# Page compression of the sample group inside the prompt attention's loop, and projection in half pieces

**Profiler page.** How to read it: one execution, slowest core, us unless ns; L and a number is a source line. 1 busy time by engine, 2 the same in 40 slices (tenths; PEclk the granted TensorE clock), 3 DMA queues, 4 the chain that set the end, 5 groups by cost and what they waited for, 6 DMA issues and landing times. The chain is left out here.

```text
span 3853.5 us, 63602 instructions
## 1 busy us (share of the span) xinstructions
PE 3312.4 (86%) x22223; PEld 3152.1 (82%) x22223; DVE 1386.5 (36%) x2070; ACT 1373.5 (36%) x2233; POOL 1511.1 (39%) x972
## 2 busy tenths in 40 slices
PE   6968887565578886999999998899996999999998
PEld 6957775564378885999999998888884999999998
DVE  4054442002024445543333333054345533334332
ACT  2135552010034443344343442334332344343442
POOL 3320001442322223266666664223221366666664
PEclk9878886786589998999999999999998999999999
DMA  2400001994210002144444443110111134444444
GB/s 77 139 10 1 0 1 50 301 314 127 62 39 34 33 23 83 56 138 133 135 138 147 143 153 97 51 34 33 50 45 66 62 131 133 135 141 134 139 155 129
DMA packets 161278, 373.19 MB, mean 97 GB/s; under 512 B 22506, under 2 KB 81258, under 8 KB 159548
## 3 DMA queue, kind: packets, MB, share of 16 engines
q1 hardware_dynamic: 119932, 311.00, 25.1%
q10 hardware_dynamic: 29440, 32.78, 2.6%
q0 software_dynamic: 11776, 27.80, 2.2%
HBM read 352.80 MB, written 22.89 MB: 97 GB/s over the span
## 5 line engine op out<-in xcount | busy, mean ns | idle before, releaser
L510 POOL TENSOR_TENSOR back_WL<-back_RAW,back_WH 128x1024 fp32r<-128x1024 f32 (+1 forms) x408 | 954.3, 2345 | 679.9 <-ACT back_WH L622 678.2
L560 PE MATMUL PS<-back_TH,back_WH 128*128 128x344 f32 x2112 | 677.5, 321 | 16.2 <-DVE back_TL L731 16.2
L560 PE MATMUL PS<-back_TL,back_WH 128*128 128x344 f32 x2112 | 675.5, 320 | 0.0
L560 PE MATMUL PS<-back_TH,back_WL 128*128 128x344 f32 x2112 | 675.2, 320 | 0.0
L622 ACT ACTIVATE back_WH<-back_RAW 128x1024 fp32r<-128x1024 f32 (+1 forms) x408 | 421.6, 1034 | 529.4 <-DMA back_RAW<-in_w 358.2
L560 PEld LDWEIGHTS PS<-back_TH,back_WH 128*128 128x128 f32 x2112 | 398.5, 189 | 17.9 <-issue 13.7
L560 PEld LDWEIGHTS PS<-back_TL,back_WH 128*128 128x128 f32 x2112 | 398.5, 189 | 0.0
L560 PEld LDWEIGHTS PS<-back_TH,back_WL 128*128 128x128 f32 x2112 | 398.4, 189 | 0.0
L776 DVE TENSOR_TENSOR back_HL<-back_TMP,back_HH 128x344 f32 x132 | 323.6, 2451 | 137.3 <-ACT back_HH L635 137.3
L1118 PE MATMUL PS<-layer_XH,layer_WH 128*128 128x344 f32 x960 | 329.9, 344 | 30.9 <-POOL layer_WL L1067 26.8
L560 PE MATMUL PS<-back_HH,back_WH 128*128 128x344 f32 x1056 | 338.4, 320 | 0.0
(11 more groups left out here) (391 smaller groups left out, 5892.6 us busy)
## 6 DMA issues: line engine op xcount, KB each, us to landing
back_RAW<-in_w SPq DMA_DIRECT2D x360, 512.0 KB, 3.3
layer_AR<-in_cmp POOLq DMA_DIRECT2D x192, 128.0 KB, 5.3
layer_AR<-in_cmp SPq DMA_DIRECT2D x192, 128.0 KB, 5.3
back_RAW<-in_w SPq DMA_DIRECT2D x48, 384.0 KB, 3.2
layer_AR<-in_cmp ACTq DMA_DIRECT2D x128, 128.0 KB, 4.8
layer_WR<-in_w_even SPq DMA_DIRECT2D x54, 256.0 KB, 2.7
layer_WR<-in_w_odd SPq DMA_DIRECT2D x50, 256.0 KB, 2.9
XT<-in_xT SPq DMA_DIRECT2D x4, 1032.0 KB, 8.0
```

The costliest lines, as they stand in the source:

```text
L510: pool.tensor_tensor(lo, raw, hi.bitcast(F32), ALU.subtract).then_inc(wl_ready, 1)
L560: mm = pe.matmul(m.PS[:, bank, 0:CH], wgt[:, t % RING, w], tok[:, k0 + k], start=(k0 + k + n == 0), stop=(last and n == 2 and k == kt - 1))
```

**Old kernel.**

| what | value |
|---|---|
| time, median of 3 runs | 3862.53 us |
| profiled execution, its own time | 3855.02 us |
| profiled execution, its span | 3853.5 us |
| granted TensorE clock, mean over the span | 0.916 |
| PE busy | 3312.4 us (86%) |
| DVE busy | 1386.5 us (36%) |
| ACT busy | 1373.5 us (36%) |
| POOL busy | 1511.1 us (39%) |
| GB/s of the DMA engines, mean over the span | 97 |
| GB/s, 700 to 900 us | 282 to 319 |
| waits of PE on page transfers, 670 to 914 us | 65.0 us in 13 waits |

**Task.**

```python
def compress_blocks(x, pe, w1, w2):            # x: (B, 128 blocks, 64 tokens, G=2, dh=64)
    z = (x + pe[:, None, :]).transpose(0, 1, 3, 2, 4).reshape(B, n, G, l * dh)
    return jax.nn.silu(z @ w1) @ w2            # hidden layer (4096 -> 64), silu, second layer (64 -> 64)

past = pool[i, page_table]                     # 8 x 64 pages of 128 tokens
kc = compress_blocks(blocks[:, :, :, 0], cmp_pos[0], cmp_w1[0], cmp_w2[0])
vc = compress_blocks(blocks[:, :, :, 1], cmp_pos[1], cmp_w1[1], cmp_w2[1])
s_c = q . kc * scale - slope * dist            # softmax, then top 16 blocks, then attention over them
```

```python
def step(S, inp):
    o = (q * exp(b)) @ S + a @ v               # a: the chunk's own, causal and decayed, scores
    S = exp(bl)[..., None] * S + (k * exp(bl - b)).T @ v
```

**Patch.** The phase that compressed the pages is gone; its work is spread over the loop of the prompt attention. Each of the 4 iterations takes 4 units: the first unit's hidden layer stands right behind the compressed-block scores, the others at the end of steps 9, 17 and 25, each in one accumulator and one row of 64 matmuls (128 recorded instructions); the second layer follows a step later. Silu is made of ACT's exp and four DVE instructions. Pages have one buffer of a unit in place of two, and come from SyncE and GpSimd in halves of 16, gated by the end of the unit's predecessor in the hidden layer. Buffer and weights lie where the tokens' upper and lower halves (XH, XL, 4.2 MB each) were, so these are written to DRAM from the projection phase on and read back during the window attention of the samples. The first unit's pages, the page table and the compression's weights are fetched in the preparation phase. In both linear attentions the 12 pieces of projection that stand in the chunks are placed as 24 halves of 6 matmuls, three in each chunk; the evacuation of the first accumulator third moves from chunks 0 and 4 to chunks 1 and 5.

```diff
@@ projection
+            act.wait_ge(xl_ready, KT)
+            act.dma_start(d["xl"], m.XL[:].bitcast(F32)).then_inc(m.aside, 16)
+            act.dma_start(d["xh"], m.XH[:].bitcast(F32)).then_inc(m.aside, 16)
@@ linear attention, both
-    FILL = [((0, 0), (0, 1)), ((0, 2),), ((0, 3), (0, 4)), ((0, 5),), ((1, 0), (1, 1)), ((1, 2),), ((1, 3), (1, 4)),
-            ((1, 5),)]
+    FILL = [[(c // 4, n // 2, n % 2) for n in range(c % 4 * 3, c % 4 * 3 + 3)] for c in range(QT)]
+            def piece(h, pos, j, part=None):
 
                 c, half = j // 2, j % 2
-                if c == 0:
+                if c == 0 and part != 1:
                     pe.wait_ge(wl_ready[half], h * NTL + pos + 1 + ONE)
-                if half == 0:
+                if half == 0 and part != 1:
                     pe.wait_ge(acc_read, (h * NTL + pos) * 3 + c - 1 + HEAD)
-                for k in range(KT // 2):
+                for k in range(KT // 2) if part is None else range(part * 2, part * 2 + 2):
                     x = half * (KT // 2) + k
...
             def steps(h, more):
                 for c in range(QT):
                     levels(h, c)
+                    if more:
+                        piece(h + 1, *FILL[c][0])
                     if c >= 1:
                         update(h, c - 1)
                     if c >= 2:
                         pe.wait_ge(o_read, h * (QT + 1) + c - 1 + ONE)
                     turn(p_k, KS[:, c % 2, LEVELS]).then_inc(kt_ready, 1)
-                    pieces = FILL[c] if more else ()
-                    for pos, j in pieces[0:1]:
-                        piece(h + 1, pos, j)
+                    if more:
+                        piece(h + 1, *FILL[c][1])
                     if c + 2 < QT:
                         sums(h, c + 2)
                     if c >= 1:
                         outputs(h, c - 1)
-                    for pos, j in pieces[1:]:
-                        piece(h + 1, pos, j)
+                    if more:
+                        piece(h + 1, *FILL[c][2])
                 update(h, QT - 1)
...
-                        if c % 4 == 0:
+                        if c % 4 == 1:
                             evac(h + 1, c // 4, 0)
                         elif c % 4 == 2:
@@ preparation of the attention, SyncE, then GpSimd
+            sp.wait_ge(m.aside, 32)
+            sp.dma_start(m.PTAB, d["pages"]).then_inc(m.tab_in, 16)
+            sp.dma_start(m.W1C, d["w1_c"]).then_inc(m.w1c_in, 16)
+            sp.dma_start(m.PEJ, d["pe_c"]).then_inc(m.w1c_in, 16)
+            for half in HALVES:
+                sp.dma_start(m.W2C[half], d["w2_hd"]).then_inc(m.w1c_in, 16)
+            sp.wait_ge(m.tab_in, 16)
+            fetch_pages(sp, m, d, 0, 0, UNIT // 2, m.page_sp)
             sp.dma_start(d["win_kept"], d["win_rows"][:, 1:, :]).then_inc(rows_out, 16)
             sp.wait_ge(rows_out, 16)
             sp.wait_ge(kv_out, 16)
...
+            pool.wait_ge(m.tab_in, 16)
+            fetch_pages(pool, m, d, 0, UNIT // 2, UNIT // 2, m.page_pool)
@@ attention, SyncE, GpSimd
+        BURST = {QT + 1: 1, 2 * QT + 1: 2, 3 * QT + 1: 3}
+            def fetch(r, n):
+                fetch_pages(sp, m, d, r * UNITS + n, 0, UNIT // 2, m.page_sp, (h_sum, r * UNITS + n + ONE))
+
+            with sp.Fori(0, R - 1) as r:
+                for n in range(1, UNITS + 1):
+                    fetch(r, n)
+            for n in range(1, UNITS):
+                fetch(R - 1, n)
...
+                pool.wait_ge(h_sum, r * UNITS + n + ONE)
+                pool.sem_inc(pool_go, 1)
+                fetch_pages(pool, m, d, r * UNITS + n, UNIT // 2, UNIT // 2, m.page_pool)
@@ attention, TensorE
+            pe.wait_ge(m.w1c_in, 64)
+            for j in range(32):
+                for kv, half in enumerate(HALVES):
+                    mm = pe.matmul(m.PS[half, 4 + kv, 0:1], m.W1C[:, kv, j], m.PEJ[:, kv, j:j + 1],
+                                   start=(j == 0), stop=(j == 31))
+            mm.then_inc(bias_sum, 1)
             with pe.Fori(0, R) as r:
+                def hidden(n, bank):
+                    pe.wait_ge(m.page_sp, r * (UNITS * UNIT * 8) + (n + 1) * UNIT * 8)
+                    pe.wait_ge(m.page_pool, r * (UNITS * UNIT * 8) + (n + 1) * UNIT * 8)
+                    for j in range(32):
+                        for kv, half in enumerate(HALVES):
+                            mm = pe.matmul(m.PS[half, bank, 0:P].rearrange("p (a b) -> p a b", b=4),
+                                           m.W1C[:, kv, j], m.PB[:, :, kv, j], start=(j == 0), stop=(j == 31))
+                    mm.then_inc(h_sum, 1)
+
+                def second(n, bank):
+                    u = n % 2
+                    pe.wait_ge(hs_ready, (r * UNITS + n + 1) * 2 + ONE)
+                    pe.matmul(m.PS[:, bank, 0:P], m.W2C[HALVES[0]].rearrange("p a b -> p (a b)"),
+                              m.HS[HALVES[0]].rearrange("p a b -> p (a b)"), start=True, stop=True)
+                    for g in range(G):
+                        mm = pe.matmul(m.PS[HALVES[u], bank, P + g * DH:P + (g + 1) * DH], m.HS[HALVES[1], g],
+                                       m.W2C[HALVES[1], 1], start=True, stop=True)
+                    mm.then_inc(c_sum, 1)
...
+                    if s in BURST:
+                        pe.wait_ge(hs_ready, (r * UNITS + BURST[s] + 1) * 2 + ONE)
+                    if s - 1 in BURST:
+                        pe.wait_ge(c_read, (r * UNITS + BURST[s - 1] + 1) * 2 + ONE)
...
+                hidden(0, 6)
...
+                second(0, 7)
                 for b in range(2):
...
+                        pe.wait_ge(o_added, r * NS + s - 1 + ONE)
+                        hidden(BURST[s], 6 + s % 2)
+                    if s - 1 in BURST:
+                        pe.wait_ge(o_added, r * NS + s - 1 + ONE)
+                        second(BURST[s - 1], 6 + s % 2)
@@ attention, ScalarE
+                def falling(n, bank):
+                    act.wait_ge(h_sum, r * UNITS + n + 1 + ONE)
+                    act.wait_ge(hs_ready, (r * UNITS + n) * 2 + ONE)
+                    act.activation(m.CE, m.PS[:, bank, 0:P], ACT.Exp, bias=m.BIA[:, 1:2], scale=-1.0).then_inc(e_ready, 1)
+
+                falling(0, 6)
...
+                    if s in BURST:
+                        falling(BURST[s], 6 + s % 2)
@@ attention, VectorE
+                def silu(n, bank):
+                    dve.wait_ge(e_ready, r * UNITS + n + 1 + ONE)
+                    dve.tensor_scalar(m.CE, m.CE, 1.0, None, ALU.add).then_inc(e_step, 1)
+                    dve.wait_ge(e_step, (r * UNITS + n) * 2 + 1 + ONE)
+                    dve.reciprocal(m.CE, m.CE).then_inc(e_step, 1)
+                    dve.wait_ge(e_step, (r * UNITS + n) * 2 + 2 + ONE)
+                    dve.wait_ge(c_sum, r * UNITS + n + ONE)
+                    for g in range(G):
+                        dve.scalar_tensor_tensor(out=m.HS[:, g].rearrange("p (n h) -> p n h", h=2),
+                                                 in0=m.PS[:, bank, 0:P].rearrange("p (n g h) -> p g n h", g=G, h=2)[:, g],
+                                                 scalar=m.BIA[:, 0:1],
+                                                 in1=m.CE.rearrange("p (n g h) -> p g n h", g=G, h=2)[:, g],
+                                                 op0=ALU.add, op1=ALU.mult).then_inc(hs_ready, 1)
+
+                def compressed(n, bank):
+                    u, at = n % 2, r * (UNITS // 2 * G) + n // 2 * G
+                    dve.wait_ge(c_sum, r * UNITS + n + 1 + ONE)
+                    dve.tensor_copy(m.KCSX[:, ds(at, G), u * BLK:(u + 1) * BLK],
+                                    m.PS[0:DH, bank, 0:P].rearrange("p (a b) -> p a b", b=BLK)).then_inc(c_read, 1)
+                    dve.tensor_copy(m.VCSX[HALVES[u], ds(at, G)],
+                                    m.PS[HALVES[u], bank, P:2 * P].rearrange("p (a b) -> p a b", b=DH))\
+                       .then_inc(c_read, 1)
...
+                silu(0, 6)
+                compressed(0, 7)
...
+                        silu(BURST[s], 6 + s % 2)
+                    if s - 1 in BURST:
+                        compressed(BURST[s - 1], 6 + s % 2)
@@ memory and the fetch
+HALVES = [slice(kv * DH, (kv + 1) * DH) for kv in range(2)]
+UNIT = NPG // 2
+UNITS = NB * 2 // R
...
+    m.PB = carve(nc.alloc_sbuf_tensor_at("cmp_PB", [P, UNIT * 256], F32, offset=m.at_xh), 0, (UNIT, 2, 32, 4))
+    X = nc.alloc_sbuf_tensor_at("cmp_X", [P, KT * TOK], F32, offset=m.at_xt)
...
+def fetch_pages(eng, m, d, unit, first, count, sem, before=None):
+
+    for n in range(first, first + count, 4):
+        pages = [eng.value_load(m.PTAB[0:1, ds(unit * UNIT + (n + k), 1)]) for k in range(4)]
+        if n == first and before is not None:
+            eng.wait_ge(*before)
+        for k in range(4):
+            eng.dma_start(m.PB[:, n + k:n + k + 1].rearrange("p n a b c -> p n (a b c)"),
```

(98 more changed lines are left out.)

30 lines of the change are left out of this document (22 added, 8 removed).

**Estimate beforehand.** The prediction took page transfers at 285 GB/s to bound the compression phase, and moved its work into the transfer-free prompt attention: 3862 - 242 + 148 + 8 + 7 + 10 + 3 - 10 = 3786 us, range 3745 to 3835.

**Outcome.** New time over old: 0.969, so faster.

The changed kernel took 3745.60 us, the median of 4 runs (3739.89 to 3751.27), against 3861.06 us before, the median of 4 (3857.02 to 3878.39): a ratio of 0.969, 95% interval 0.966 to 0.972, so some 116 us less. The profiled execution took 3748.16 us.

What follows compares the result with a forecast made beforehand.

Steps and rivals of the forecast that it cites:

- the price of the move in the attention: Prompt attention's loop: compression units there add 148 us off the loop's head and 8 us at it.
- the price ahead of the loop: Preparation, before the attention's loop: bias matmuls add 7 us and 16 GpSimd page issues about 10 us.
- the worth of the half pieces: Linear attentions: half pieces between levels and updates, where PE waits 21.9 and 14.8 us in HGRN2, save 10 us.
- the page transfers bound the compression phase: Compression phase, 670 to 912 us: transfers at 285 GB/s bound it, with 65.0 us of PE page waits; 242 us removed.
- 12 bursts: Attention loop, units away from its head: hidden layer 8.2 us, second layer about 1, refill 3 each; 148 us in all.
- the four at the head: Attention loop's head: 4 units fall into the 44.3 us softmax wait, costing some 2 us each for silu and copies, 8 us.
- bias matmuls: Compression work moved to the attention: its bias matmuls add 7 us.
- page issues: Preparation: GpSimd is busy to its end, 9.77 of 10 us, so 16 issues behind it add about 10 us.
- reading the tokens back: Samples' window attention: reading the tokens from DRAM mostly fits into it and adds 3 us.
- The rival, late pages: Attention loop: one buffer exposes pages by 8 us at 12 bursts, adding 96 us, about 3880 us; chance of slower 0.05.

**Why the prediction was right in direction and too small.**

Forecast were 3786 us, 76 us less than the 3862 us it started from; measured were 3745.6 us against 3861.1 us, 116 us less, at the low edge of the stated range. The main cause of the gain is that the compression phase had been bound by its page transfers, and that these run beside the attention's matmuls without a measurable cost. That part of the forecast held. Three terms of its sum failed: the price of the move in the attention was 15 us too high, the price ahead of the loop 11 us too high, and the worth of the half pieces 10 to 16 us too low. By terms:

- **That the page transfers bound the compression phase and would vanish from PE's path: right, and the main cause.** The phase took 242 us with PE busy for 152 of them. With the phase kept where it was and the pages fetched for the first sample only, the kernel took 3778.35 us, 78 us less than before; the first hidden layer to the last went from 209 to 134 us. Moved into the attention, which had no transfers, the pages cost nothing that can be measured: without any page transfer in that loop the kernel took 3738.96 us against 3745.60 (ratios to before 0.968 and 0.969, intervals overlapping), and PE's work there was 437.1 against 438.9 us. The Trainium skill, page "Trainium Architecture — The Big Picture", section "What this means for kernel authors", says that engine lanes and DMA ports of SBUF are separate sides that can't contend; this pair of runs agrees. With the move alone the kernel took 3765.05 us, 98 us less: the 78 us of pages, and the rest from the merging itself: without later pages the phase still took 167.5 us, of which 31 went by until its first hidden layer, for weights and first pages, and the move pays 151 us (140.6 in the attention, 10.6 ahead of it).
- **That the move costs 156 us in the attention (12 bursts, the units away from the loop's head, of 12.3 us, and 8 us for the four at the head): 140.6 us measured, 15 too many.** The term was mis-sized, and chiefly in the burst. One burst cost 11.2 us: 7.7 us of hidden layer (forecast 8.2, read from the old phase, where the clock was 0.83), 1.0 us of second layer, and 2.5 us of waits for silu, sums and pages (29.5 us in 12 bursts; forecast 3). That is 13 us in 12 bursts. (The forecast's own parts, 8.2, about 1 and 3, give 12.2 and not 12.3.) The units at the head cost 5 us in place of 8: 30.7 us of matmuls and waits, less the 25.7 us that PE had waited for the softmax there (with the first iteration, whose wait ends where this stretch begins, that wait fell from 44.3 to 7.9 us). What the forecast had let stand moved too, but about evened out: PE's waits for ACT at the transposes fell from 25.4 to 15.5 us, the wait ahead of the compressed-block scores grew from 4.5 to 9.2 us for a reason that no trace shows, and the attention's other matmuls took 6 us longer. In all PE had 138.1 us more work and only 2.5 us more idle time. With 1/16 of the hidden layer the attention was 74 us shorter, so PE's own time is the larger part of the price.
- **That half pieces are worth 10 us, since most of two waits in HGRN2 (21.9 and 14.8 us) lies in the head that has no pieces: this step failed.** The profile before shows the contrary: 26.7 us of the two waits lie in the three heads with pieces, 10.1 us in the last head. With half pieces the 26.7 us became 14.0, and the 10.1 us stayed. Alone the half pieces brought 25.6 us (ratio 0.9936, 0.9916 to 0.9956), and on top of the move 19 us (3765.05 to 3745.60). HGRN2's time without PE work fell from 79.4 to 66.1 us. GLA has the same loop and was left out of the forecast; its time without PE work fell from 65.7 to 61.6 us (58.0 in the changed kernel). That is 17 us of the 25.6; the rest is not accounted for wait by wait. With the whole first piece merely moved behind the levels' matmuls the kernel took 3874.63 us, 18 us more than before: the sums of GLA then waited 15.5 us for DVE in place of 5.8, and its time without PE work rose to 82.2 us. So the place alone is not what helps. That the halves work because each of a chunk's three gaps gets one fits both runs, but halves at the old places, and the later evacuation of the first accumulator third, were not tried alone.
- **That bias matmuls and 16 page issues of GpSimd add 17 us ahead of the loop: 5.6 us measured.** The page issues (forecast 10 us) were the term that failed. The stretch in which GpSimd was seen busy to its end (230 to 240 us) belongs to the attention's opening; in the preparation GpSimd had stood idle for 42 us, and there it now issues its 16 pages, done by 200 us and idle for 28 us more. VectorE's first work on the compressed keys came 8 us later than before, of which 5 us were already lost in the projection, so 3 us at most are theirs. The bias matmuls (forecast 7 us) took 7.0 us, and VectorE waited 4.8 us for them, so most of them was paid. The first hidden layer cost nothing: it ran in PE's wait ahead of the first score, which fell from 18.5 to 7.9 us. From VectorE's first work on the masks to that score it took 19.5 us in place of 22.4, for a reason that no run shows. Not foreseen were 5.0 us in the norm and projection, where 8.5 MB of tokens are now written to DRAM and the transfers take a share of 0.42 in place of 0.22 up to 95 us. GpSimd waited 11.3 us there for the projection's weights, which it had not before, and PE 3.0 us for GpSimd. In all four traces with the move PE has this wait (3.0 to 3.5 us) and the projection ends at 172.1 to 174.8 us; in the four without it PE has no such wait, and the projection ends at 166.8 to 169.3 us.
- **That reading the tokens back adds 3 us: nothing measured.** From the last values to the window attention's last matmuls it is 64.0 us before and 64.1 after.
- **The rival, late pages: fell.** PE waited 2.7 us for pages in the loop.

Of the 31 us that the pair of traces gained beyond the forecast, 15 are the attention, 18 the two linear attentions (27.8 us in place of 10), and 6 what lies ahead of the loop (11.4 less 5.0); against them stand 10 us in the FFN stages, which scatter by as much. The terms had all been rounded against the change, so their errors added up where the range had treated them as if they would cancel.

**What to carry to other kernels.**

A phase that is bound by transfers and a phase that is bound by TensorE and moves nothing belong together: here the combination cost 140.6 us for 132 us of the guest's matmuls, and a gap that the host has at a fixed place (here 8 to 9 us of waiting for a softmax in each later iteration) paid for a guest that fits into it. The guest's matmul time is best read at the clock that it will have: in the waiting phase the hidden layer took 8.2 us a unit, in the busy loop 7.7. Filler work between dependent steps is worth trying in parts small enough that each gap of the loop gets one: here whole pieces put into the gaps that had cost 14.8 us in all uncovered others. When a wait is counted for such a change, it is counted head by head and in each phase that runs the same loop: the 10 us of the forecast came from putting most of the wait in the wrong head and from leaving GLA out.

**What the runs showed of the hardware.**

- Shortening work can cost clock. The granted clock has two levels, 1.2 and 2.4 GHz (0.5 and 1.0 in the rows). From the mean clock and the length of the attention its time at the lower level is estimated at 73 us before (0.90 of 363.1 us), 71 us with the whole hidden layer (0.93 of 503.7 us), and 129 us with 1/16 of it (0.85 of 429.9 us). So the higher mean after the change comes from a longer stretch at the upper level, and not from less time at the lower one. The values' matmuls took 139.9, 144.4 and 148.7 us in those three; they took longer after than before at about the same time on the lower level, as PE had stood idle for more of that time before (at the head of the second iteration it was busy for 13.8 of 24 us, after the change for 20.6).
- Before, PE waited 9 us at the head of the second iteration, and the 24 us from there on (326 to 350 us) had a mean of 0.57, most of it the lower level of 1.2 GHz; with the hidden layer in that wait the same place (371 to 395 us) had 0.76, and with 1/16 of it (353 to 377 us) 0.57 again. The clock comes back later than the work: with the hidden layer there, behind a wait of 3.2 us, PE was busy for all of 373 to 381 us at a mean clock of 0.57. The Trainium skill, page "TensorE: Matmul & The Clock Gate", Part 1, says that the throttled state is the default and activity releases it; these rows agree.
- The old phase shows what waiting costs: a clock of 0.83 with PE waiting for pages, 0.99 without, and the same hidden-layer matmuls at 131.0 and 115.1 us.
- The mean clock of a stage varies from one execution to the next with the same instructions: whole pieces in HGRN2 ran at 0.92 and 0.95, 398.6 and 389.0 us of PE time. A difference of 10 us in one stage of one pair of traces is not yet a finding.
- Transfers of 128 KB, issued from two queues with a median of 2.9 us from issue to landing, and engines at work beside them: 124 GB/s in the loop had no measurable effect on DVE (busy for 209.8 us, and for 209.9 without them) or PE (438.9 and 437.1 us).
- Large stores can hold up small loads that something waits for. While two stores of 4128 KB were under way (up to 432 GB/s), a weight transfer came late enough that GpSimd waited 9.4 us for it and PE 3.0 us behind GpSimd.
